# Split rotary tables, silu built from exp and ln, a deferred transpose of the mix and a staged attention numerator in a hybrid encoder layer

## The chip, the cores and the metric

The program runs on the 8 cores of one Trainium2 chip, each core with its own stream of the prompt and two of the running streams. The time is the device time of one execution, in microseconds, of the slowest core. The work of a core is spread over five engines: TensorE (PE, matrix products and transposes; PEld is its weight load), VectorE (DVE), ScalarE (ACT), GpSimd (POOL) and SyncE (SP, which here only issues DMAs). Each engine takes its instructions in the order in which the program gives them; between engines, semaphores make an instruction wait.

## What is computed

One layer of an encoder. Two mixers read the same input projection; their outputs go through one output projection, a residual with layer norm (LN1), a squared-ReLU MLP and a second layer norm.

```
rq, rk, rv, rg, sq, sk, sv = split(x @ w_in)          # 512,512,512,512,512,128,128 columns
rq, rk = rope(rq), rope(rk * 128**-0.5)                # all 128 dims
sq, sk = rope(sq, first 16 dims), rope(sk, first 16 dims)
o    = retention(rq, rk, rv)                           # chunkwise, 4 heads, decaying state S
ret  = silu(rg) * (groupnorm(o) * gn_w)
swa  = softmax over own chunk, two chunks before and a sink logit, of sq.sk / 8, times sv
x    = LN1(ALPHA * x + concat(ret, swa) @ w_out)
y    = LN2(ALPHA * x + relu(x @ w_up)**2 @ w_down)
```

A core has 2048 prompt frames and 2 x 16 sample frames. The sample part has the same steps with a cache in place of earlier chunks.

## The kernel before

The frames are cut into 17 tiles (`NT`): 16 of 128 prompt frames and one of 64 rows for the sample frames. Stage 1 handles the mixers and LN1 tile by tile, stage 2 the MLP over all frames (it is not touched by the change).

Stage 1 is three generators per tile. `front(t)` transposes the input (four fp32 transposes, a copy by ACT into `xT`, four more, a second copy) and makes the six projections `proj(0)` to `proj(5)`, with the banks of PSUM (`PB[1]`, `PB[2]`) taken in turn: q into bank 1, k into 2, v into 1, the gate g into 2, sq into 1, sk and sv into 2. DVE rotates q and k (`rope_ret`) and sq and sk (`rope_swa`); PE transposes the rotated rows in bank 0. `back_prompt(t)` runs retention (`ret_gen`: scores, `scT`, state `S`, group norm, and the product with the gate, `mix_tm`) beside the window attention (`swa_gen`: for each of the two chunks `cc` of a tile and both key groups g, scores, exp into `PT`, the product with the values and a column of ones that gives numerator and denominator in one bank, and the division as exp(-ln(den)) into `swaT`). `out_proj_ln1(t)` multiplies `mixT` and `swaT` with `w_out` (16 matmuls into banks 1 and 2), adds the residual in `yacc` and applies LN1.

While tile t is in `back_prompt`, the generators of `front(t+1)` and, behind it, `out_proj_ln1(t-1)` are stepped in turn with it. The order in which each `I(...)` is reached is the order of its engine's queue; nothing reorders it afterwards. A name in `reads` and `writes` makes a dependency, and two engines that read the same PSUM bank wait for each other too. The gate `gw[p]` that `front(t+1)` makes is used in `back_prompt(t+1)`, a tile later.

The page and the trace name every instruction by line 172, the line that emits it, so instructions are told apart by the tensors in their names (buffer numbers are left out).

Of the kernel before, what the change touches and what calls it, by code (L numbers as in the profile page):

```python
# [253 lines left out]
def build_nc():  # L254
# [46 lines left out]
    with es:  # L301
# [122 lines left out]
        def front(t):  # L424
# [3 lines left out]
            rtb, rtn = rtab[p], "rtab%d" % p  # L428
# [27 lines left out]
            def rope_ret(bank, toff, dst, dname):  # L456
                ps4 = PB[bank][0:Rr, :].rearrange("p (h two i) -> p h two i", h=4, two=2)
                dst4 = dst[0:Rr, :].rearrange("p (h two i) -> p h two i", h=4, two=2)
                cb = rtb[0:Rr, toff:toff + 256].rearrange("p (h i) -> p h i", h=4)
# [2 lines left out]
                I("dve", "tensor_tensor", rt[0][0:Rr], x1, cb, op=ALU.mult, reads=[RB[bank], rtn], writes=[RT[0]])
                I("dve", "tensor_tensor", rt[1][0:Rr], x2, sbb, op=ALU.mult, reads=[RB[bank], rtn], writes=[RT[1]])
                I("dve", "tensor_tensor", rt[2][0:Rr], x2, cb, op=ALU.mult, reads=[RB[bank], rtn], writes=[RT[2]])
                I("dve", "tensor_tensor", rt[3][0:Rr], x1, sbb, op=ALU.mult, reads=[RB[bank], rtn], writes=[RT[3]])
# [501 lines left out]
```

How the kernel before makes its waits and increments, by code:

```python
                def body(eng):  # L168
                    for waits, o in plans[ename]:
                        for key, val in waits:
                            eng.wait_ge(semh(key), val)
                        ins = getattr(eng, o.meth)(*o.args, **o.kw)
                        if o.sem is not None:
                            ins.then_inc(semh(o.sem), 16 if o.is_dma else 1)
                    if ename == "sp":
                        for f in finals:
                            eng.wait_ge(semh(f.sem), f.val)
```

## Time and profile before

| | us |
|---|---|
| median of 2 runs | 1296.84 (1294.12 to 1299.56) |
| the profiled execution | 1295.27 |
| its span on the slowest core, 3 | 1293.7 |
| PE busy / DVE / ACT / POOL in the span | 962.2 / 481.0 / 445.7 / 314.6 |

Start times in the trace are microseconds from the start of the span of core 3. A row of a timeline is "start, length, engine, operation, output <- inputs, shape, how many", and in square brackets how long the engine sat idle before it and what it waited for. The length of several instructions in a row runs from the first start to the last end.

### The profile page before, as it was taken

The numbers are of one execution on the slowest core, as the hardware profiler recorded it, in microseconds if no ns is written. First come the engines' busy times: TensorE is split into PE (matmuls) and PEld (weight loads), VectorE is DVE, ScalarE is ACT, GpSimd is POOL, SyncE is SP. The second block draws the span as 40 slices with busy tenths as digits, with TensorE's granted clock in tenths as the row PEclk, the third lists the DMA queues.
The fourth block names the chain that finished last, engine by engine and source line by source line (L and its number), as shares of the span: only waits on it lengthen the run. The fifth ranks groups of instructions, "written<-read, shape, count | busy, mean of one in ns | idle before, by whom it ended". The sixth has DMA issues, their size and how long they took to land.

```text
span 1293.7 us, 15697 instructions; the slowest of 8 cores (1289.9 to 1293.7 us)
## 1 busy us (share of the span) xinstructions
PE 962.2 (74%) x4838; PEld 450.6 (35%) x4838; DVE 481.0 (37%) x1217; ACT 445.7 (34%) x944; POOL 314.6 (24%) x364
## 2 busy tenths in 40 slices
PE   2667667766766676677643899999998999977862
PEld 0133333333333333333312444444443444423321
DVE  0144555546555554555553222112221221223331
ACT  1254544454454445545422322121111112134222
POOL 7300000000000000000003522252225223286556
PEclk9998888889888888888876999999999999989885
DMA  9931001110110111000017550062008000010111
GB/s 184 161 78 33 20 30 33 33 34 18 34 32 19 33 34 33 18 21 5 9 35 105 101 89 1 1 87 44 1 1 130 1 1 1 1 66 33 50 49 70
DMA packets 29589, 55.93 MB, mean 43 GB/s; under 512 B 4034, under 2 KB 13314, under 8 KB 29506
## 3 DMA queue, kind: packets, MB, share of 16 engines
q0 software_dynamic: 18256, 24.81, 13.4%
q1 hardware_dynamic: 11250, 30.10, 7.3%
q8 instruction: 41, 0.67, 0.2%
q14 instruction: 42, 0.34, 0.1%
HBM read 70.23 MB, written 9.47 MB: 62 GB/s over the span
## 4 chain that ended last, share of the span: by engine, by line
PE 56%; DVE 14%; issue 10%; ACT 10%; DMA 4%; POOL 4%; DVEq 1%; ACTq 0%; POOLq 0%; SPq 0%
PE pb L172 56%; DMA WA<-w_in 4%; DVE rt L172 3%; POOL hT L172 3%; DVE on L172 2%; DVE lst L172 2%; DVE yacc L172 2%; ACT yacc L172 1%; ACT Sg L172 1%; ACT lve L172 1%; ACT rden L172 1%; ACT hr L172 1%; DVE mix_tm L172 1%; DVE scT L172 1%; ACT x1bf L172 1%
## 5 line engine op out<-in xcount | busy, mean ns | idle before, releaser
L172 PE MATMUL pb<-WA,xT 128*128 128x512 bf16 (+2 forms) x816 | 234.2, 441 | 12.2 <-DMA WA<-w_in 10.7
L172 PE MATMUL pb<-x1T,WA 128*128 128x512 bf16 (+1 forms) x1120 | 221.0, 348 | 25.2 <-ACT hr L172 24.3
L172 ACT ACTIVATE hr<-pb 128x512 bf16<-128x512 f32 (+1 forms) x160 | 83.2, 522 | 421.8 <-PE pb L172 378.3
L172 DVE TENSOR_TENSOR yacc<-yacc,pb 128x512 f32<-128x512 f32 (+1 forms) x136 | 93.4, 687 | 352.1 <-PE pb L172 352.0
L172 POOL TENSOR_TENSOR hT<-hr 128x512 bf16<-128x512 bf16 (+1 forms) x160 | 141.4, 893 | 330.2 <-ACT hr L172 330.1
L172 POOL TENSOR_TENSOR gw<-gw,gnw_b 128x512 f32<-128x512 f32 (+1 forms) x17 | 21.5, 1263 | 572.4 <-ACT gw L172 572.4
L172 PE MATMUL pb<-WB,hT 128*128 128x512 bf16 (+1 forms) x544 | 130.7, 398 | 28.9 <-POOL hT L172 28.9
L172 PEld LDWEIGHTS pb<-x1T,WA 128*128 128x128 bf16 x1120 | 96.9, 99 | 139.1 <-issue 38.2
L172 PEld LDWEIGHTS pb<-WA,xT 128*128 128x128 bf16 (+1 forms) x816 | 89.3, 115 | 138.8 <-issue 98.3
L172 DVE TENSOR_TENSOR rt<-pb,rtab_sb 128x256 f32<-128x256 f32 (+5 forms) x272 | 65.6, 303 | 160.6 <-PE pb L172 136.8
L172 PE MATMUL pb<-WA,hT 128*128 128x512 bf16 (+1 forms) x544 | 121.8, 383 | 2.4 <-POOL hT L172 2.4
L172 PEld LDWEIGHTS pb<-WB,hT 128*128 128x128 bf16 (+1 forms) x544 | 55.1, 102 | 102.1 <-issue 45.7
L172 PE MATMUL pb<-identf_sb,xf 128*128 128x128 f32 (+1 forms) x136 | 29.7, 359 | 81.6 <-ACT xT L172 72.4
L172 PEld LDWEIGHTS pb<-WA,hT 128*128 128x128 bf16 (+1 forms) x544 | 53.8, 100 | 67.2 <-issue 6.9
L172 PE MATMUL pb<-ident_sb,mix_tm 128*128 128x128 bf16 (+1 forms) x68 | 9.5, 291 | 85.9 <-DVE mix_tm L172 85.9
L172 ACT CAST v_tm<-pb 128x512 bf16<-128x512 f32 (+1 forms) x17 | 10.0, 586 | 164.4 <-PE pb L172 164.4
L172 ACT ACTIVATE PT<-pb 64x512 bf16<-64x512 f32 (+1 forms) x124 | 56.3, 479 | 10.9 <-PE pb L172 6.6
L172 ACT ACT_TABLE_LOAD x35 | 44.9, 1283 | 26.5 <-DMA sink_f<-sinks 20.8
L172 PEld LDWEIGHTS pb<-identf_sb,xf 128*128 128x128 f32 (+1 forms) x136 | 19.4, 181 | 87.4 <-issue 85.6
L172 DVE BATCH_NORM_STATS2 lst<-yacc 128x6 f32<-128x512 f32 (+1 forms) x68 | 47.1, 693 | 6.6
L172 DVE TENSOR_TENSOR swaT<-pb,rden 64x128 bf16<-64x128 f32 (+1 forms) x136 | 37.7, 277 | 26.0 <-ACT scT L172 7.4
L172 PE MATMUL pb<-sqT,skT 64*64 64x256 bf16 (+1 forms) x190 | 38.6, 338 | 7.5 <-DVE swaT L172 7.5
(119 smaller groups left out, 1066.4 us busy)
## 6 DMA issues: line engine op xcount, KB each, us to landing
rtab_sb<-rtab SPq DMA_DIRECT2D x17, 520.0 KB, 3.7
xf<-xp SPq DMA_DIRECT2D x16, 512.0 KB, 3.8
y_p<-yacc SPq DMA_DIRECT2D x16, 512.0 KB, 2.6
WA<-w_up POOLq DMA_DIRECT2D x28, 256.0 KB, 9.4
WA<-w_in POOLq DMA_DIRECT2D x40, 128.0 KB, 27.0
WA<-w_down POOLq DMA_DIRECT2D x16, 256.0 KB, 20.2
WB<-w_down POOLq DMA_DIRECT2D x16, 256.0 KB, 18.5
WB<-w_out POOLq DMA_DIRECT2D x8, 256.0 KB, 28.9
```

The source lines that it names most:

```text
L172: ins = getattr(eng, o.meth)(*o.args, **o.kw)
```

## The change

- The rotary table of a tile, `rtab` (1040 columns, two buffers), becomes one buffer `rtabm` with the 1024 columns for q and k, loaded anew for the next tile as soon as DVE has rotated k, and two small buffers `rtabs` of 16 columns for sq and sk.
- Silu of the gate was one ACT instruction (and a one-element Ln behind it). Now ACT makes exp(-g), then ln(1 + that), then exp(-that); POOL multiplies by the group norm weight as before; and a new DVE instruction multiplies by g itself, which it reads from bank 2.
- The four transposes of `mix_tm` and the copy into `mixT` move from the end of `groupnorm_and_mix(t)` to the beginning of `out_proj_ln1(t)`, one tile later. They go through bank 0 instead of bank 3; `mix_tm` gets two buffers and `mixT` one.
- The numerator of the window attention is copied by ACT from PSUM into `numS`, and the two products on DVE read `numS` and `rden` (now in partitions 0 to 63).

```diff
+        rtabm = sb1("rtabm_sb", [128, 1024], F32)
+        rtabs = [sb1("rtabs_sb%d" % i, [128, 16], F32) for i in range(2)]
+        numS = [sb1("numS%d" % i, [64, 256], F32) for i in range(2)]
...
             rope_ret(2, 512, k_tm[p], "k_tm%d" % p)
+            if t + 1 < NT:
+                DMA("sp", rtabm[:, :], rtab_d[t + 1][:, 0:1024], writes=["rtabm"])
...
             proj(3, 2)
-            I("act", "activation", gw[p][0:Rr, :], PB[2][0:Rr, :], AF.Silu, reads=[RB[2]], writes=["gw%d" % p])
-            I("act", "activation", lnd[:, 1:2], lnd[:, 0:1], AF.Ln, reads=["lnd"], writes=["lnd2"])
+            gres = "gw%d" % p
+            I("act", "activation", gw[p][0:Rr, :], PB[2][0:Rr, :], AF.Exp, scale=-1.0, reads=[RB[2]], writes=[gres])
+            I("act", "activation", gw[p][0:Rr, :], gw[p][0:Rr, :], AF.Ln, bias=epsc[0:Rr, 2:3], reads=[gres, "epsc"], writes=[gres])
+            I("act", "activation", gw[p][0:Rr, :], gw[p][0:Rr, :], AF.Exp, scale=-1.0, reads=[gres], writes=[gres])
             I("pool", "tensor_tensor", gw[p][0:Rr, :], gw[p][0:Rr, :], gnw_b[0:Rr, :], op=ALU.mult,
-              reads=["gw%d" % p, "gnw_b"], writes=["gw%d" % p])
+              reads=[gres, "gnw_b"], writes=[gres])
+            I("dve", "tensor_tensor", gw[p][0:Rr, :], PB[2][0:Rr, :], gw[p][0:Rr, :], op=ALU.mult, reads=[RB[2], gres], writes=[gres])
...
-            I("dve", "tensor_tensor", mix_tm[0:Rr, :], on[0:Rr, :], gw[p][0:Rr, :], op=ALU.mult,
-              reads=["on", "gw%d" % p], writes=["mix_tm"])
-            for h in range(4):
-                I("pe", "transpose", PBb[3][:, h * 128:h * 128 + Rr], mix_tm[0:Rr, h * 128:(h + 1) * 128], idR,
-                  reads=["mix_tm", "ident"], writes=[RB[3]])
-            I("act", "copy", mixT2[p][:, :, 0:Rr], PBb[3][:, 0:512].rearrange("p (h n) -> p h n", h=4)[:, :, 0:Rr],
-              reads=[RB[3]], writes=["mixT%d" % p])
+            I("dve", "tensor_tensor", mix_tm2[p][0:Rr, :], on[0:Rr, :], gw[p][0:Rr, :], op=ALU.mult,
+              reads=["on", "gw%d" % p], writes=["mix_tm%d" % p])
...
         def out_proj_ln1(t):
             Rr = 64 if t == NTP else 128
+            pp = t % 2
+            for h in range(4):
+                I("pe", "transpose", PBb[0][:, h * 128:h * 128 + Rr], mix_tm2[pp][0:Rr, h * 128:(h + 1) * 128], ident[0:Rr, 0:Rr],
+                  reads=["mix_tm%d" % pp, "ident"], writes=[RB[0]])
+            I("act", "copy", mixT[:, :, 0:Rr], PBb[0][:, 0:512].rearrange("p (h n) -> p h n", h=4)[:, :, 0:Rr],
+              reads=[RB[0]], writes=["mixT"])
+            yield
...
-            rd = rden[64:128, g * 256:(g + 1) * 256]
+            rd = rden[0:64, g * 256:(g + 1) * 256]
             I("act", "activation", rd, PB[sc_a][64:128, 0:256], AF.Ln, reads=[RB[sc_a]], writes=["rden%d" % g])
+            I("act", "copy", numS[g][:, :], PB[sc_a][0:64, 0:256], reads=[RB[sc_a]], writes=["numS%d" % g])
             I("act", "activation", rd, rd, AF.Exp, scale=-1.0, reads=["rden%d" % g], writes=["rden%d" % g])
             yield
-            numv = PB[sc_a][0:64, 0:256].rearrange("p (r2 par q) -> p r2 par q", r2=2, par=2)
+            numv = numS[g][:, :].rearrange("p (r2 par q) -> p r2 par q", r2=2, par=2)
```

What the queues look like around the change, for one tile in the middle of stage 1. PE before, from the projection of v to the out projection (`pb2<-WA,xT 128x512` is the gate, `pb1` behind it sq, `pb2 128x256` sk and sv):

```order
L172 MATMUL pb2<-WA,xT 128x512 x8
L172 MATMUL pb3<-ident_sb,mix_tm 128x128 [waits s_dve]
L172 MATMUL pb3<-ident_sb,mix_tm 128x128 x3
L172 MATMUL pb1<-WA,xT 128x512 x8
L172 MATMUL pb2<-WA,xT 128x256 [waits s_act]
L172 MATMUL pb2<-WA,xT 128x256 x7
...
L172 MATMUL pb0<-ident_sb,sq_tm 64x128 [waits s_dve]
...
L172 MATMUL pb1<-WB,mixT0 128x512 [waits d17,s_dve]
...
L172 MATMUL pb5<-PT,svcx1 128x256 [waits s_act]
```

The same stretch of PE's queue in the changed kernel:

```order
L172 MATMUL pb2<-WA,xT 128x512 x8
L172 MATMUL pb1<-WA,xT 128x512 [waits s_act]
L172 MATMUL pb1<-WA,xT 128x512 x7
L172 MATMUL pb2<-WA,xT 128x256 [waits s_act,s_dve]
L172 MATMUL pb2<-WA,xT 128x256 x7
...
L172 MATMUL pb0<-ident_sb,sq_tm 64x128 [waits s_dve]
...
L172 MATMUL pb0<-ident_sb,mix_tm0 128x128 [waits s_act]
L172 MATMUL pb0<-ident_sb,mix_tm0 128x128 x3
L172 MATMUL pb5<-PT,svcx1 128x256 [waits s_act]
...
L172 MATMUL pb1<-WB,mixT 128x512 [waits s_act,d17,s_dve]
```

The transposes of `mix_tm` have left the place between the gate and sq; the projection of sk and sv now also waits for DVE; and the products with `PT` of the second chunk have come ahead of the out projection, which waits for ACT.

DVE before, from the group norm statistics to the rotation of sq:

```order
L172 BN_AGGR gmv<-gst 128x2 [waits s_dve] x4
L172 TENSOR_SCALAR on<-pb4,gmv,grs 128x128 [waits s_dve,s_act]
L172 TENSOR_SCALAR on<-pb4,gmv,grs 128x128 [waits s_dve] x3
L172 TENSOR_TENSOR mix_tm<-on,gw1 128x512 [waits s_dve,s_pool]
L172 TENSOR_TENSOR swaT1<-pb5,rden 64x2x64 [waits s_act]
...
L172 TENSOR_TENSOR rt0<-pb1,rtab_sb0 128x64 [waits s_pe,s_act]
```

And in the changed kernel:

```order
L172 BN_AGGR gmv<-gst 128x2 [waits s_dve] x4
L172 TENSOR_TENSOR gw0<-pb2,gw0 128x512 [waits s_pe,s_act,s_pool]
L172 TENSOR_SCALAR on<-pb4,gmv,grs 128x128
L172 TENSOR_SCALAR on<-pb4,gmv,grs 128x128 [waits s_dve] x3
L172 TENSOR_TENSOR mix_tm1<-on,gw1 128x512 [waits s_dve]
L172 TENSOR_TENSOR swaT1<-numS0,rden 64x2x64
...
L172 TENSOR_TENSOR rt0<-pb1,rtabs_sb0 128x64 [waits s_pe,s_act,d45]
```

The new product with g (`gw0`, for the next tile) stands between the statistics and the normalisation `on` of the present tile (`gw1` is the present tile's gate).

ACT before, from the second division to the copy of the input (`lve` and `lrs` are LN1's):

```order
L172 ACTIVATE PT2<-pb6 64x256 [waits s_act]
L172 ACTIVATE lve<-lmv,epsc 128x1 [waits s_dve]
L172 ACTIVATE lrs<-lve 128x1 [waits s_act]
L172 ACTIVATE rden<-pb5 64x256 [waits s_pe]
L172 ACTIVATE rden<-rden 64x256 [waits s_act]
L172 ACTIVATE rden<-pb7 64x256 [waits s_pe]
L172 ACTIVATE rden<-rden 64x256 [waits s_act]
L172 CAST xT<-pb0 128x512 [waits s_pe] x2
```

And in the changed kernel:

```order
L172 ACTIVATE PT2<-pb6 64x256 [waits s_act]
L172 COPY mixT<-pb0 128x512 [waits s_pe]
L172 ACTIVATE rden<-pb5 64x256 [waits s_pe]
L172 COPY numS0<-pb5 64x256
L172 ACTIVATE rden<-rden 64x256 [waits s_act]
L172 ACTIVATE rden<-pb7 64x256 [waits s_pe]
L172 COPY numS1<-pb7 64x256
L172 ACTIVATE rden<-rden 64x256 [waits s_act]
L172 ACTIVATE lve<-lmv,epsc 128x1 [waits s_dve]
L172 ACTIVATE lrs<-lve 128x1 [waits s_act]
L172 CAST xT<-pb0 128x512 [waits s_pe] x2
```

The division has moved from behind LN1's two small instructions to ahead of them, and the copy into `mixT` now follows the last `PT`.

## Rows read from the trace of the kernel before

**Rows 1.** Busy time by stretch: length and share, PE, PEld, DVE, ACT, POOL, clock, DMA.

```profile
100.00:640.00 540.00, 375.02 (x1991) 184.78 (x1989) 296.21 (x857) 262.11 (x574) 18.57 (x15) 0.87 0.09 26
```

**Rows 2.** The chain of waits: one place, found again 13 tiles later.

```profile
135.22 5.01 PE pb L172 x14
...
623.66 4.86 PE pb L172 x14
```

**Rows 3.** Timeline of PE, tile 1, tile 9 and the sample tile.

```profile
96.28 1.09 PE L172 MATMUL pb<-identf_sb,xf 128*128 128x128 f32 x4 [1.39 <-ACT xT L172]
...
389.75 0.38 PE L172 MATMUL pb<-WB,swaT 128*128 128x512 bf16 x1
...
396.02 1.08 PE L172 MATMUL pb<-identf_sb,xf 128*128 128x128 f32 x4 [4.02 <-ACT xT L172]
...
398.01 1.59 PE L172 MATMUL pb<-sqT,skT 64*64 64x256 bf16 x6 [0.47 <-DVE swaT L172]
...
416.80 0.58 PE L172 MATMUL pb<-ident_sb,mix_tm 128*128 128x128 bf16 x4 [4.67 <-DVE mix_tm L172]
...
422.68 0.61 PE L172 MATMUL pb<-ident_sb,sq_tm 128*64 128x128 bf16 x8 [0.64 <-DVE rt L172]
...
424.25 1.02 PE L172 MATMUL pb<-WB,mixT 128*128 128x512 bf16 x4 [0.53 <-DVE skT L172]
...
426.83 1.03 PE L172 MATMUL pb<-WB,swaT 128*128 128x512 bf16 x4
...
661.36 1.86 PE L172 MATMUL pb<-WB,swaT 128*128 128x512 bf16 x4 [6.41 <-DVE swaT L172]
```

**Rows 4.** Timeline of ACT, tile 9.

```profile
393.38 0.20 ACT L172 ACTIVATE lrs<-lve 128x1 f32<-128x1 f32 x1
...
395.29 0.59 ACT L172 CAST xT<-pb 128x512 bf16<-128x512 f32 x1
...
413.52 0.20 ACT L172 ACTIVATE grs<-gve 128x4 f32<-128x4 f32 x1
...
415.42 1.28 ACT L172 ACT_TABLE_LOAD   x1
416.72 0.60 ACT L172 ACTIVATE gw<-pb 128x512 f32<-128x512 f32 x1
...
424.47 2.01 ACT L172 ACTIVATE PT<-pb 64x512 bf16<-64x512 f32 x4
```

**Rows 5.** Groups by line of ACT, 0 to 640: count, busy us, mean ns, idle.

```profile
L172 ACT ACT_TABLE_LOAD x33 | 42.3, 1283 | 26.5 <-DMA sink_f<-sinks 20.8 <-PE pb L172 5.1
...
L172 ACT ACTIVATE rden<-pb 64x256 f32<-64x256 f32 x62 | 23.0, 371 | 1.1 <-PE pb L172 0.3
```

**Rows 6.** Timeline of POOL, tile 9.

```profile
417.45 1.27 POOL L172 TENSOR_TENSOR gw<-gw,gnw_b 128x512 f32<-128x512 f32 x1 [36.12 <-ACT gw L172]
```

**Rows 7.** Timeline of DVE, tile 9.

```profile
413.83 1.96 DVE L172 TENSOR_SCALAR on<-pb,gmv,grs 128x128 f32<-128x128 f32 x4 [1.64 <-ACT grs L172]
415.96 0.69 DVE L172 TENSOR_TENSOR mix_tm<-on,gw 128x512 bf16<-128x512 f32 x1 [0.17 <-DVE on L172]
416.68 1.45 DVE L172 TENSOR_TENSOR swaT<-pb,rden 64x128 bf16<-64x128 f32 x4
421.45 0.61 DVE L172 TENSOR_TENSOR rt<-pb,rtab_sb 128x64 f32<-128x64 f32 x4 [3.33 <-ACT sq_tm L172]
```

**Rows 8.** Busy time microsecond by microsecond; the third number from the end is the clock.

```profile
95.00:96.00 1.00, 0.00 (x0) 0.00 (x0) 0.70 (x3) 0.89 (x3) 0.00 (x0) 0.80 0.00 0
...
402.00:403.00 1.00, 1.00 (x4) 0.39 (x3) 0.00 (x0) 0.00 (x0) 0.00 (x0) 0.60 0.06 25
...
416.00:417.00 1.00, 0.20 (x3) 0.23 (x4) 0.93 (x2) 0.99 (x2) 0.00 (x0) 0.72 0.00 0
...
419.00:420.00 1.00, 1.00 (x4) 0.32 (x3) 0.00 (x0) 0.29 (x1) 0.00 (x0) 0.57 0.06 16
```

**Rows 9.** DMA issues: count, size, median us from issue to landing.

```profile
rtab_sb<-rtab SPq DMA_DIRECT2D x17, 520.0 KB, 3.7
```

More of the change, by code:

```diff
@@ L371, in build_nc @@
         on = sb1("on", [128, 512], F32)
-        mix_tm = sb1("mix_tm", [128, 512], BF16)
-        mixT2 = [sb1("mixT%d" % i, [128, 4, 128], BF16) for i in range(2)]
+        mix_tm2 = [sb1("mix_tm%d" % i, [128, 512], BF16) for i in range(2)]
+        mixT = sb1("mixT", [128, 4, 128], BF16)
         PT = sb1("PT", [64, 3, 256], BF16)
@@ L376, in build_nc @@
         rden = sb1("rden", [128, 512], F32)
-        esink = rden[0:1, 0:256].bitcast(BF16)
+        esink = sb1("esink", [1, 512], BF16)
         swaT2 = [sb1("swaT%d" % i, [128, 4, 128], BF16) for i in range(2)]
@@ L395, in build_nc @@
         DMA("sp", xf[0][:, :], xp[0:128, :], writes=["xf0"])
-        DMA("sp", rtab[0][:, :], rtab_d[0], writes=["rtab0"])
+        DMA("sp", rtabm[:, :], rtab_d[0][:, 0:1024], writes=["rtabm"])
+        DMA("sp", rtabs[0][:, :], rtab_d[0][:, 1024:1040], writes=["rtabs0"])
         for (c0, c1) in COLG:
@@ L412, in build_nc @@
         I("pool", "memset", epsc[:, 1:2], LN_EPS, writes=["epsc"])
+        I("pool", "memset", epsc[:, 2:3], 1.0, writes=["epsc"])
         I("pool", "memset", lnd[:, :], 1.0, writes=["lnd"])
@@ L427, in front @@
             p = t % 2
[L428 removed]
+            rts, rtsn = rtabs[p], "rtabs%d" % p
             idR = ident[0:Rr, 0:Rr]
@@ L446, in front @@
             if tn < NT:
-                DMA("sp", rtab[tn % 2][:, :], rtab_d[tn], writes=["rtab%d" % (tn % 2)])
+                DMA("sp", rtabs[tn % 2][:, :], rtab_d[tn][:, 1024:1040], writes=["rtabs%d" % (tn % 2)])
             yield
@@ L458, in rope_ret @@
                 dst4 = dst[0:Rr, :].rearrange("p (h two i) -> p h two i", h=4, two=2)
-                cb = rtb[0:Rr, toff:toff + 256].rearrange("p (h i) -> p h i", h=4)
-                sbb = rtb[0:Rr, toff + 256:toff + 512].rearrange("p (h i) -> p h i", h=4)
+                cb = rtabm[0:Rr, toff:toff + 256].rearrange("p (h i) -> p h i", h=4)
+                sbb = rtabm[0:Rr, toff + 256:toff + 512].rearrange("p (h i) -> p h i", h=4)
                 x1, x2 = ps4[:, :, 0, :], ps4[:, :, 1, :]
[L462 to L465, printed above, removed]
+                I("dve", "tensor_tensor", rt[0][0:Rr], x1, cb, op=ALU.mult, reads=[RB[bank], "rtabm"], writes=[RT[0]])
+                I("dve", "tensor_tensor", rt[1][0:Rr], x2, sbb, op=ALU.mult, reads=[RB[bank], "rtabm"], writes=[RT[1]])
+                I("dve", "tensor_tensor", rt[2][0:Rr], x2, cb, op=ALU.mult, reads=[RB[bank], "rtabm"], writes=[RT[2]])
+                I("dve", "tensor_tensor", rt[3][0:Rr], x1, sbb, op=ALU.mult, reads=[RB[bank], "rtabm"], writes=[RT[3]])
                 I("dve", "tensor_tensor", dst4[:, :, 0, :], rt[0][0:Rr], rt[1][0:Rr], op=ALU.subtract,
@@ L599, in out_proj_ln1 @@
                 for kc in range(8):
-                    lhsT = mixT2[t % 2][:, kc, 0:Rr] if kc < 4 else swaT2[t % 2][:, kc - 4, 0:Rr]
+                    lhsT = mixT[:, kc, 0:Rr] if kc < 4 else swaT2[pp][:, kc - 4, 0:Rr]
                     I("pe", "matmul", PB[bank][0:Rr, :], lhsT=lhsT, rhs=Wo[:, kc, hf * 512:(hf + 1) * 512],
-                      start=(kc == 0), stop=(kc == 7), reads=[("mixT%d" if kc < 4 else "swaT%d") % (t % 2), "wo_%d" % kc], writes=[RB[bank]])
+                      start=(kc == 0), stop=(kc == 7), reads=["mixT" if kc < 4 else "swaT%d" % pp, "wo_%d" % kc], writes=[RB[bank]])
             yield
@@ L642, in swa_chain @@
                 I("dve", "tensor_tensor", swaT2[p][par * 64:(par + 1) * 64, g * 2:(g + 1) * 2, cc * 64:(cc + 1) * 64],
-                  numv[:, :, par, :], rdv[:, :, par, :], op=ALU.mult, reads=[RB[sc_a], "rden%d" % g], writes=["swaT%d" % p])
+                  numv[:, :, par, :], rdv[:, :, par, :], op=ALU.mult, reads=["numS%d" % g, "rden%d" % g], writes=["swaT%d" % p])
             yield
```

15 lines of the change are left out of this document (7 added, 8 removed).

## The prediction

> **What bounds the kernel now.** I read the busy time by stretch first. In the middle of stage 1, 100 to 640 us, PE is busy 375 of 540 us and no other engine reaches 300 [rows 1]: nothing is full, so the time is set by waits. The chain of waits then shows one pattern per tile; from 135.22 to 623.66 the same place comes back 13 times, one period is 37.57 us [rows 2]. Stage 2 is not touched, so I work out one period and multiply by 14 (tiles 1 to 14), then add the two ends.
>
> In tile 9 I follow PE's idle times. It stands still 4.67 us before the transposes of `mix_tm`, which wait for DVE, and 4.02 us before the second four transposes of the input, which wait for ACT's copy; other waits are 0.47 (DVE's `swaT` frees the score banks), 0.64 and 0.53 [rows 3]. The second number to see is the clock. After the 4.67 us the clock falls within 416 to 417 and is back within 419 to 420; after the 4.02 us it is back only within 402 to 403 [rows 8]. So PE ran at 1.2 GHz for about 3.2 us in one place and 6.6 us in the other. An idle of 4 us isn't needed: in tile 1 the clock fell within 95 to 96, while the idle time was 1.39 us, after a stretch of scattered small work [rows 3, 8].
>
> **The change part by part.** Times are those of tile 9; "rotation" is the first `rope_swa` instruction for sq, at 421.45 before [rows 7].
>
> Step A, the gate on DVE. Before, ACT's `grs` ends at 413.72 [rows 4] and DVE begins `on` at 413.83 [rows 7]. In the new queue the product with g stands ahead of `on`, and it needs ACT, then POOL. ACT after `grs`: the four `rden` instructions, which took 413.72 to 415.42 [rows 4]; two `numS` copies, priced as `rden<-pb` of the same shape, 0.37 each [rows 5], of which overlap hides part, so 0.3 to 0.75, I take 0.5; three passes over the gate at 0.60, the row of the one it had [rows 4], with a semaphore's 0.1 between them, 2.0. That gives 417.9. POOL begins 0.13 behind ACT (417.32 to 417.45) and takes 1.27 [rows 4, 6]: 419.3. The product on DVE is priced as `mix_tm`, same shape, 0.69 [rows 7], with 0.13 ahead: 420.1. Only then come `on` and `mix_tm`, 2.85 from 413.83 to 416.68, and `swaT`, 1.45 [rows 7]: the rotation begins at 424.4 instead of 421.45. **+3.0**, bounds 2.5 to 3.5.
>
> What the 4.67 us stall turns into: PE no longer waits for `mix_tm` and goes straight from the gate's projection, done at 412.1, to sq's, done by 414. But the projection of sk and sv writes bank 2, from which DVE reads g at 419.4 to 420.1. PE stands 6 us there: the new wait is longer than the one removed. Queued behind it on PE are the scores of the second chunk and everything up to the out projection; behind the waiting product on DVE are `on`, `mix_tm`, `swaT` and both rotations. Nothing hides it.
>
> Step B, from the rotation to the out projection. Before, 421.45 to 424.25, 2.8 [rows 3, 7]. Now the transposes of `mix_tm`, the products with `PT` and ACT's copy into `mixT` come first, and that copy follows the last `PT`, which ends at 424.47 + 2.01, 5.03 behind the rotation [rows 4]. The copy costs what `xT`'s does, 0.59 [rows 4]: 5.7. **+2.9**; where the clock is low the eight transposes of sq (0.61 [rows 3]) take up to twice as long, so up to +3.4. I take 3.2.
>
> Step C, the clock in the out projection. Its 16 matmuls took 424.25 to 427.86, 3.6 us [rows 3], at the high clock. Now they follow a stall of 6 us, some 3 us of work, and 7 us of scattered transposes and small products that wait in turn for DVE and ACT, the kind of stretch after which the clock fell in tile 1. Bounds: 0 if the clock is up; if it stays low 3.2 us, half of that is lost, +1.6; if 6.6 us, +3.3. I take **+2.4**, between the last two, as the stretch resembles both.
>
> Step D, from the out projection to the next tile's scores. Before, its last matmul ended at 390.13 and the scores began at 398.01: 7.9 [rows 3]. On ACT, `lrs` ended at 393.58 and the `xT` copy began at 395.29, behind the four `rden` [rows 4]. These now run during the out projection, which saves 1.7; and the scores no longer wait 0.47 for `swaT` behind LN1's three long instructions on DVE [rows 3]. **-2.2**. What is late next there is LN1's own chain to `lrs`, 3.45 us, unchanged.
>
> Step E, the clock after that. PE now idles about 3.5 us there, not 4.02; I assume the same 6.6 us at the low clock, so 0; if only 3.2, -1.7.
>
> The rest costs nothing where its cover holds. The large table has one buffer: its load is issued after k's rotation and lands in some 3.7 us [rows 9]; the next q is rotated 30 us later, and if it were late q would wait. On SP only the next tile's small loads are queued behind it. POOL has nothing else: it had idled 36 us [rows 6].
>
> The table loads. Two switches per tile, 1.28 us each (33 in stretch 0 to 640), disappear, as `rden`'s Ln and Exp already alternate without one [rows 4, 5]. `gw` began 0.02 us behind its load [rows 4], so a switch cost 1.3 us and no more. They stood ahead of the gate and ahead of the `mixT` copy, and PE then waited for DVE's `skT`, not for ACT [rows 3]: they were not on the path. The Trainium skill, "ScalarE: Activation LUTs", What ACT_TABLE_LOAD costs, adds a drain of about 1.38 us to each switch, 2.66 in all; by that ACT would be freed of 5.3 us per tile rather than 2.6. The trace doesn't agree: the 0.02 us leaves no room for it.
>
> Sum per tile: 3.0 + 3.2 + 2.4 - 2.2 + 0 = +6.4, bounds 2.5 + 2.9 + 0 - 2.2 - 1.7 = +1.5 and 3.5 + 3.4 + 3.3 - 2.2 = +8.0. Times 14: +90 (+21 to +112). Ends: tile 0 has step A alone, +3; the last prompt tile +6; in the sample tile PE waited 6.41 us for `swaT` behind LN1's long instructions [rows 3], which now come later, and the sample attention no longer queues behind `mix_tm`: about -6. Together +3. The profiled execution took 1295.3, so 1295.3 + 93 = 1388; the median of the runs lies 1.6 above it: **1390**.
>
> **Rivals.** (1) Not slower: the clock stays up. Steps A, B and D add 3.0 + 2.9 - 2.2 = +3.7; if the shorter idle time of 3.5 us keeps the 2.4 GHz for the scores and the two projections after it, half of 6.6 us comes back, and with step C at 0 the period is 37.57 + 0.4: 1297 + 14 x 0.4 + 3 = 1306. It decides in the first microsecond after that idle time. Against it: the clock fell in tile 1 with 1.39 us idle, and a 6 us stall is certain. Half of it (step E pays in part, step C is small) gives +2 to +3 a tile, 1328 to 1345, still slower.
>
> (2) Faster: ACT's switches were the limit all along. Then 33 x 1.28 = 42 us go and 1255 results. For it: PE waits 4.02 us for ACT once per tile. Against it: that wait is for LN1's chain, where no switch stands. By the Trainium skill's figure the same rival would give 33 x 2.66 = 88 us, 1209.
>
> (3) The change doesn't do what it says: the compiler still places switches, now between Exp and Ln, if it chose separate tables. Three a tile, 3.8 us, would all lie in step A: 14 x 3.8 = 53 more, 1443. Against it: Exp and Ln alternate in `rden` now, 62 times, with 33 loads in all.
>
> **How the numbers follow.** My forecast (steps A to D, clock lost in the out projection at least in part, 1350 to 1412) has 0.71; the half-way case of (1), 1328 to 1350, 0.13; (1) in full, 0.07; (2) 0.05, with its weaker forms; (3) and other new waits above 1415, 0.04. The range for 8 in 10 is 1330 to 1415: it takes in the forecast and the half-way case. A measurement of this kernel tells about 2% from no change, so slower begins at 1323. Slower: 0.71 + 0.13 + 0.04 = 0.88, less 0.02 for the tail of the half-way case; same: 0.07 and that 0.02; faster 0.05.
>
> **What would show it.** In the profile after: no `ACT_TABLE_LOAD` in stage 1 but one or two (right table); PE idle about 6 us ahead of the 256-column projection, released by DVE `gw` (step A); DVE idle about 7 us ahead of `gw`, released by POOL; the out projection beginning about 6 us behind the rotation (B) and taking 5 to 7 us at a clock of 0.5 (C); 5.7 us from its end to the scores (D); a period near 44 us. The prediction is wrong if the gate's product is ready when DVE comes to it, or if the clock in the out projection reads 1.0 throughout.

## The result, and the profile after

The changed kernel takes 1370.01 us (median), the one before 1296.04: ratio 1.0567, interval [1.0552, 1.0581]. It is slower by 74 us; 93 were forecast. The profiled execution took 1369.39 us, 74.1 more than that of before.

One stretch first, busy time by stretch (length, PE, PEld, DVE, ACT, POOL, clock, DMA share, GB/s). A tile has the same work for PE as before; in the same 540 us fewer of its instructions fall (1747 for 1991), at a mean clock of 0.74 for 0.87 [rows 1]: more waiting, and more of the work at the low clock. Times in a profile run from the start of the span of its own slowest core, here core 1.

```profile
100.00:640.00 540.00, 363.03 (x1747) 176.44 (x1748) 261.27 (x752) 225.34 (x542) 17.28 (x14) 0.74 0.08 25
```

What was waited for in 100 to 680 us (us in total, times, longest). PE now waits for the gate's product, which waits for POOL: neither of the first two lines is there before.

```profile
DVE gw L172 <- POOL gw L172: 93.5, 13, 7.4
...
PE pb L172 <- DVE gw L172: 84.0, 13, 6.5
...
PE pb L172 <- ACT xT L172: 48.3, 14, 3.6
...
PE pb L172 <- ACT sqT L172: 13.1, 13, 1.0
```

Timeline of PE, one tile (to be laid beside [rows 3]). The scores that begin a period stand at 101.37 and at 704.40, 14 tiles later: 43.07 us a tile in place of 37.57.

```profile
101.37 1.49 PE L172 MATMUL pb<-sqT,skT 64*64 64x256 bf16 x6
...
422.86 1.86 PE L172 MATMUL pb<-WA,xT 128*128 128x256 bf16 x8 [6.46 <-DVE gw L172]
...
428.00 1.03 PE L172 MATMUL pb<-ident_sb,sq_tm 128*64 128x128 bf16 x8 [1.85 <-DVE rt L172]
...
430.27 0.59 PE L172 MATMUL pb<-ident_sb,mix_tm 128*128 128x128 bf16 x4 [1.03 <-ACT sqT L172]
431.23 0.80 PE L172 MATMUL pb<-PT,svcx 64*128 64x256 bf16 x3 [0.38 <-ACT PT L172]
...
433.36 1.89 PE L172 MATMUL pb<-WB,mixT 128*128 128x512 bf16 x4
...
437.17 1.03 PE L172 MATMUL pb<-WB,swaT 128*128 128x512 bf16 x4
...
442.27 0.72 PE L172 MATMUL pb<-identf_sb,xf 128*128 128x128 f32 x4 [3.64 <-ACT xT L172]
...
443.35 1.48 PE L172 MATMUL pb<-sqT,skT 64*64 64x256 bf16 x6
...
704.40 1.48 PE L172 MATMUL pb<-sqT,skT 64*64 64x256 bf16 x6
```

The same tile on DVE [rows 7], and on ACT [rows 4]: `grs` ends at 416.27, but DVE's queue has the gate's product ahead of `on`, so `on` begins at 422.63 and not 0.1 us behind `grs`; the rotation begins at 426.77.

```profile
422.02 0.69 DVE L172 TENSOR_TENSOR gw<-pb,gw 128x512 f32<-128x512 f32 x1 [7.28 <-POOL gw L172]
422.63 1.96 DVE L172 TENSOR_SCALAR on<-pb,gmv,grs 128x128 f32<-128x128 f32 x4
...
426.77 0.62 DVE L172 TENSOR_TENSOR rt<-pb,rtabs_sb 128x64 f32<-128x64 f32 x4
427.30 0.55 DVE L172 TENSOR_TENSOR sq_tm<-rt 128x64 bf16<-128x64 f32 x2
427.80 0.42 DVE L172 TENSOR_TENSOR rt<-pb,rtabs_sb 128x16 f32<-128x16 f32 x4
428.16 0.45 DVE L172 TENSOR_TENSOR sk_tm<-rt 128x16 bf16<-128x16 f32 x2
```

```profile
416.07 0.20 ACT L172 ACTIVATE grs<-gve 128x4 f32<-128x4 f32 x1
...
418.40 0.58 ACT L172 ACTIVATE gw<-pb 128x512 f32<-128x512 f32 x1
...
430.03 2.01 ACT L172 ACTIVATE PT<-pb 64x512 bf16<-64x512 f32 x4
431.94 0.57 ACT L172 COPY mixT<-pb 128x512 bf16<-128x512 bf16 x1
```

POOL [rows 6] comes between ACT's last `gw` and DVE's product:

```profile
420.66 1.26 POOL L172 TENSOR_TENSOR gw<-gw,gnw_b 128x512 f32<-128x512 f32 x1 [41.33 <-ACT gw L172]
```

The clock by the microsecond (third number from the end) [rows 8]: it goes down in the stall and reads 0.50 until the out projection's second half, then falls again behind the wait for `xT`.

```profile
418.00:419.00 1.00, 0.00 (x0) 0.00 (x0) 0.00 (x0) 0.98 (x3) 0.00 (x0) 0.89 0.00 0
...
435.00:436.00 1.00, 1.00 (x4) 0.40 (x3) 0.00 (x0) 0.00 (x0) 0.00 (x0) 0.57 0.00 0
...
442.00:443.00 1.00, 0.73 (x7) 0.70 (x8) 0.94 (x2) 0.13 (x1) 0.00 (x0) 0.84 0.03 8
```

Groups of ACT in 0 to 640 [rows 5]: of 33 table loads one is left.

```profile
L172 ACT COPY numS<-pb 64x256 f32<-64x256 f32 x54 | 19.8, 366 | 1.3
...
L172 ACT ACT_TABLE_LOAD x1 | 1.3, 1283 | 21.3 <-DMA sink_f<-sinks 21.3
```

DMA issues [rows 9]: the single buffer of the large table lands as fast as the two did, and nothing in the list of waits names it.

```profile
rtabm_sb<-rtab SPq DMA_DIRECT2D x17, 512.0 KB, 3.8
```

For all kernels I cut a period by the same four marks, as in the steps of the prediction, and take the mean of tiles 1 to 14 of the profiled execution (starts and ends read from the timelines). E: scores to the end of `grs`; A: from there to the rotation of sq; B: to the out projection; C: its length; D: to the next scores. All in us. Some executions of every kernel are slower, with a lower granted clock on the cores of one die; profiles and ratios are of the others, and for e10, where only two of five were such, the profiled time is given.

| kernel | time | period | E | A | B | C | D |
|---|---|---|---|---|---|---|---|
| before | 1296.04 | 37.57 | 15.68 | 7.48 | 2.88 | 3.62 | 7.91 |
| after | 1370.01 | 43.07 | 15.35 | 10.51 | 6.62 | 5.56 | 5.05 |
| e1 after, Silu back | 1314.78 | 39.10 | 15.40 | 6.30 | 6.62 | 5.63 | 5.15 |
| e2 before, silu alone | 1397.12 | 43.89 | 15.81 | 13.58 | 3.00 | 3.62 | 7.88 |
| e3 before, deferral alone | 1301.23 | 38.37 | 15.40 | 5.67 | 7.07 | 5.09 | 5.15 |
| e4 after, product late | 1340.24 | 41.07 | 15.07 | 6.37 | 8.85 | 5.86 | 4.93 |
| e5 after, gate copied by ACT | 1309.07 | 39.15 | 15.38 | 5.61 | 7.78 | 5.46 | 4.92 |
| e6 after, stall filled | 1380.04 | 43.31 | 15.34 | 10.52 | 6.62 | 5.69 | 5.14 |
| e7 before, staging and split alone | 1302.78 | 37.69 | 15.50 | 7.87 | 2.96 | 3.62 | 7.73 |
| e8 after, gate copied by DVE | 1286.34 | 37.70 | 15.56 | 4.33 | 7.56 | 5.24 | 5.01 |
| e9 before, gate copied by DVE | 1349.08 | 41.30 | 15.38 | 7.82 | 4.83 | 5.39 | 7.89 |
| e10 e6, second wait filled too | 1365.83 (profiled) | 42.38 | 15.24 | 10.52 | 6.13 | 5.55 | 4.94 |
| e11 e8, POOL held back | 1276.11 | 36.83 | 15.23 | 4.32 | 6.50 | 5.71 | 5.07 |
| e12 e11, projection first | 1220.64 | 33.27 | 15.32 | 4.33 | 3.16 | 5.47 | 5.00 |

### The profile page after: what moved, and what is told of

Read it like the earlier page. It is cut to its first block, busy times and chain, and to the rows that moved or that the text cites. A ratio compares the mean times of both kernels' runs of the same rounds, so it can differ in the third digit from the quotient of the medians.

```text
span 1367.9 us, 15729 instructions; the slowest of 8 cores (1362.3 to 1367.9 us)
## 1 busy us (share of the span) xinstructions
PE 996.5 (73%) x4838; PEld 466.2 (34%) x4838; DVE 488.7 (36%) x1234; ACT 435.1 (32%) x991; POOL 314.8 (23%) x365
## 4 chain that ended last, share of the span: by engine, by line
PE 52%; ACT 15%; DVE 14%; issue 9%; POOL 5%; DMA 4%; DVEq 1%; ACTq 0%; POOLq 0%; SPq 0%
PE pb L172 52%; DMA WA<-w_in 4%; DVE rt L172 3%; POOL hT L172 2%; ACT gw L172 2%; DVE lst L172 2%; ACT rden L172 2%; DVE on L172 2%; POOL gw L172 1%; DVE yacc L172 1%; ACT sqT L172 1%; ACT yacc L172 1%; ACT PT L172 1%; DVE swaT L172 1%; ACT lve L172 1%
## 5 line engine op out<-in xcount | busy, mean ns | idle before, releaser
L172 PE MATMUL pb<-WA,xT 128*128 128x512 bf16 (+2 forms) x816 | 228.1, 436 | 114.9 <-DVE gw L172 102.6
L172 PE MATMUL pb<-identf_sb,xf 128*128 128x128 f32 (+1 forms) x136 | 24.9, 314 | 75.8 <-ACT xT L172 66.4
L172 DVE TENSOR_TENSOR rt<-pb,rtabm_sb 128x256 f32<-128x256 f32 (+1 forms) x136 | 48.0, 415 | 53.5 <-PE pb L172 53.5
L172 DVE TENSOR_TENSOR gw<-pb,gw 128x512 f32<-128x512 f32 (+1 forms) x17 | 11.7, 691 | 132.1 <-POOL gw L172 132.1
L172 PE MATMUL pb<-WB,mixT 128*128 128x512 bf16 (+1 forms) x136 | 54.8, 547 | 4.5 <-ACT mixT L172 4.5
L172 ACT ACTIVATE lve<-lmv,epsc 128x1 f32<-128x1 f32 (+1 forms) x34 | 9.9, 291 | 136.7 <-DVE lmv L172 136.7
L172 PE MATMUL pb<-WB,swaT 128*128 128x512 bf16 (+1 forms) x136 | 47.7, 487 | 0.0
L172 PE MATMUL pb<-PT,svcx 64*128 64x256 bf16 (+1 forms) x190 | 41.7, 336 | 7.5 <-ACT PT L172 7.4
```

The costliest lines, as they stand in the source:

```text
L172: ins = getattr(eng, o.meth)(*o.args, **o.kw)
```

## The experiments

The theory: the gate's path (bank 2 held until a product that waits for ACT and POOL, at the head of DVE's queue) makes the loss, and the deferral shifts time among B, C and D. Rivals: ACT's table switches or its total work, the deferral itself, or TensorE's clock after the stall.

**Which part costs.** e1 puts `Silu` and the small Ln back into the changed kernel.

```diff
-            I("act", "activation", gw[p]..., PB[2]..., AF.Exp, scale=-1.0, ...)
-            I("act", "activation", gw[p]..., gw[p]..., AF.Ln, bias=epsc[0:Rr, 2:3], ...)
-            I("act", "activation", gw[p]..., gw[p]..., AF.Exp, scale=-1.0, ...)
-            I("dve", "tensor_tensor", gw[p]..., PB[2]..., gw[p]..., op=ALU.mult, ...)
+            I("act", "activation", gw[p]..., PB[2]..., AF.Silu, ...)
+            I("act", "activation", lnd[:, 1:2], lnd[:, 0:1], AF.Ln, ...)
```

> The changed kernel with the one ACT Silu (and its small Ln) put back; the other three parts stay. Theory (the gate's product on DVE, which waits for ACT and POOL and holds bank 2, makes the loss): the 6.46 us stall of PE ahead of the 256-column projection shrinks to about 4 (bank 2 is free when Silu ends), the rotation of sq comes some 4.2 us earlier per tile, and the time falls to 1290 to 1312. Rival (the deferred transposes, which put the products with PT ahead of the out projection, make the loss): it stays above 1340.

1314.78 us, ratio 1.0129 [1.0110, 1.0147], 3 us above the theory's range: 55 of the 74 us come back, A falls by 4.2. e2 is the opposite, the four lines with a minus in the kernel before.

> The kernel before with only the gate rebuilt from Exp, Ln, Exp, POOL and the product on DVE. Theory: the product stands ahead of on and mix_tm on DVE, and PE waits for mix_tm between the projections of the gate and of sq: its stall of 4.7 us becomes about 10.5, the rotation comes 6.2 us later per tile, 1380 to 1395; this part alone costs more than the whole change. Rival (the loss is elsewhere): below 1330.

1397.12 us, 1.0765 [1.0748, 1.0782], 2 us above the theory's range: alone, the silu costs some 100 us; the period grows by 6.3 us, nearly all of it in A (+6.1). There the immediate transposes of `mix_tm` stand in PE's queue too, and what PE waits for in 100 to 680 us is the same event, later (4.67 us a tile before [rows 3]):

```profile
PE pb L172 <- DVE mix_tm L172: 136.2, 13, 10.7
```

e3 has the deferred transposes alone: the lines with a minus end `groupnorm_and_mix(t)`, those with a plus begin `out_proj_ln1(t)`.

```diff
-            for h in range(4):
-                I("pe", "transpose", PBb[3]..., mix_tm..., idR, ...)
-            I("act", "copy", mixT2[p]..., PBb[3]..., ...)
+            for h in range(4):
+                I("pe", "transpose", PBb[0]..., mix_tm2[pp]..., ident..., ...)
+            I("act", "copy", mixT..., PBb[0]..., ...)
+            yield
```

> The kernel before with only the deferred transposes of the mix (mix_tm in two buffers, transposes and copy at the start of out_proj_ln1). Theory: the 4.7 us stall on mix_tm goes, about 3.5 us remain until Silu has read bank 2, the rotation comes 2 us earlier; the out projection begins 3 to 4 us later behind the rotation, the divisions leave LN1's path (2.2 to 2.8 us); per tile between -1.3 and +1.0, so 1277 to 1310. Rival (the deferral makes the loss): above 1340.

1301.23 us, 1.0032 [1.0019, 1.0045]: about nothing, but made of large terms: A -1.8, B +4.2, C +1.5, D -2.8. PE no longer waits for `mix_tm`, but 3.61 us for ACT's Silu, and the out projection begins 5.8 us behind the transposes of sq:

```profile
421.04 1.03 PE L172 MATMUL pb<-WA,xT 128*128 128x256 bf16 x8 [3.61 <-ACT gw L172]
...
424.20 1.03 PE L172 MATMUL pb<-ident_sb,sq_tm 128*64 128x128 bf16 x8 [0.71 <-DVE rt L172]
...
429.99 1.49 PE L172 MATMUL pb<-WB,mixT 128*128 128x512 bf16 x3 [0.33 <-issue]
```

e7 has the other two parts alone, `numS` and the split tables.

> The kernel before with the staged numerator and the split rotary tables alone (Silu and the immediate mix transposes as before). Nothing is left out. Theory: the two copies add 0.5 us to ScalarE's group behind grs (2 x 0.37 us less overlap), which the mix transposes' 4.67 us wait hides, and give back 0.47 us where the scores waited for swaT: 1290 to 1300 us, no change. Rival (the 13.5 us by which the two parts made the deferred kernel longer, 1314.78 against 1301.23 us, belong to them in any company): 1306 to 1313 us.

1302.78 us, 1.0035 [1.0018, 1.0051]: +0.1 us in the mean period, +0.4 in A against -0.2 in D. Neither expectation is met in full; on top of the deferral the same parts cost more (e1 less e3, 13.5 us, +0.7 a tile). By parts the periods add to +6.3 + 0.8 + 0.1 = 7.2; together they are +5.5, mostly because with `mix_tm` out of PE's queue the silu adds 4.2 to A (after less e1) and not 6.1.

**The product's two costs.** e4 leaves the product where it reads bank 2, but moves it behind `swaT` in DVE's queue.

```diff
-            I("dve", "tensor_tensor", gw[p]..., PB[2]..., gw[p]..., op=ALU.mult, ...)
             yield
+            I("dve", "tensor_tensor", gw[p]..., PB[2]..., gw[p]..., op=ALU.mult, ...)
             proj(4, 1)
```

> The changed kernel with the gate's product on DVE written one step later, behind swaT and ahead of the rotation of sq; nothing else. It tells the two waits of step A apart, DVE's queue and bank 2. If DVE's queue is what counts: the rotation comes 4.0 us earlier, 1312. If bank 2 counts too, as I think: PE still stands 6.46 us, and the transposes of sq, which come behind the projection of sk and sv and the scores on PE, start only 1.9 us earlier: 1338 to 1348.

1340.24 us, 1.0327 [1.0311, 1.0344]. A falls by 4.1 and B grows by 2.2, PE's stall stays 6.47 us: as expected, the queue and the bank both count. e5 frees both: ACT copies g into a part of `xf` that is idle then, and POOL makes the product.

```diff
+            gS = xfp[0:Rr, 0:512]
+            I("act", "copy", gS, PB[2]..., ...)
-            I("act", "activation", gw[p]..., PB[2]..., AF.Exp, scale=-1.0, ...)
+            I("act", "activation", gw[p]..., gS, AF.Exp, scale=-1.0, ...)
...
-            I("dve", "tensor_tensor", gw[p]..., PB[2]..., gw[p]..., op=ALU.mult, ...)
+            I("pool", "tensor_tensor", gw[p]..., gw[p]..., gS, op=ALU.mult, ...)
```

> The changed kernel, but ScalarE first copies the gate's projection out of bank 2 into an SBUF tile that is free then, the exp/ln/exp run on that copy, and GpSimd makes both products; the product on VectorE is gone. Nothing is left out. Theory (bank 2 held until the product on VectorE, and that product ahead of the normalisation in VectorE's queue, make the loss): bank 2 comes free when the copy ends, some 3.7 us earlier than now, so TensorE's stall ahead of the 256-column projection falls from 6.5 to about 2.7 us, and VectorE normalises as soon as grs is there, so the rotation of sq starts 3.5 to 5.5 us earlier. Over 14 tiles that is 49 to 77 us: 1293 to 1321 us, and less if TensorE's clock falls less as well. Rival (the loss is the three activations' own time on ScalarE and the deferred transposes): no more than 1 us per tile comes back, 1356 to 1370 us.

1309.07 us, 1.0096 [1.0079, 1.0113]. The stall is what was expected, and A falls by 4.9, although ACT now passes over the gate four times: 61 us came back, so ACT's total work is not what makes the loss.

```profile
427.82 1.03 PE L172 MATMUL pb<-WA,xT 128*128 128x256 bf16 x8 [2.73 <-ACT xf L172]
```

In e8 DVE makes that copy while it is idle, and the three activations, with POOL's two products, stand behind the cast of sq.

```diff
-            I("act", "copy", gS, PB[2]..., ...)
+            I("dve", "tensor_copy", gS, PB[2]..., ...)
...
             I("act", "copy", sq_tm..., PB[1]..., ...)
+            I("act", "activation", gw[p]..., gS, AF.Exp, scale=-1.0, ...)
+            I("act", "activation", gw[p]..., gw[p]..., AF.Ln, bias=epsc[0:Rr, 2:3], ...)
+            I("act", "activation", gw[p]..., gw[p]..., AF.Exp, scale=-1.0, ...)
```

> The changed kernel, but VectorE copies the gate's projection out of bank 2 as soon as TensorE has it (VectorE is idle then), the exp/ln/exp run on that copy behind the cast of sq, and GpSimd makes both products. Nothing is left out. Theory: the stall ahead of the 256-column projection falls from 6.5 to about 1 us (0.7 us copy and its hand-over), VectorE's normalisation starts about 1 us behind grs in place of 6.5, and the rotation of sq starts 5 to 6.5 us earlier, since the cast of sq no longer stands behind the three activations. 14 x 5.5 to 14 x 7 is 77 to 98 us: 1272 to 1293 us, at or under the time of the kernel before. Rival (what holds the tile is ScalarE's total work, or the deferred transposes, so that the time is given back at the out projection): 1310 to 1340 us.

1286.34 us, 0.9924 [0.9909, 0.9939]: PE's stall ahead of the 256-column projection is gone, A is 6.2 below the changed kernel's, 84 us came back. e9 makes the same edit in the kernel before.

> The kernel before, with the silu alone rebuilt in that cheap form: VectorE copies the gate's projection out of bank 2, ScalarE's exp/ln/exp run on the copy behind the cast of sq, GpSimd makes both products; no deferred transposes, no staged numerator, one rotary table as before. Nothing is left out. Theory: the stall ahead of the 256-column projection falls from 4.67 to about 1 us and the table switches (2.6 us per tile on ScalarE) are gone; the rotation of sq starts 2.5 to 4 us earlier than in the kernel before: 14 x 2.5 to 14 x 4 is 35 to 56 us, 1240 to 1261 us. Rival (the mix transposes in the bank shared with the scores, and the out projection, take it back): 1285 to 1300 us, no change.

1349.08 us, 1.0407 [1.0392, 1.0423]: both expectations missed. One table load is left there as well, yet it is 53 us slower than before. A doesn't fall, since PE still waits for `mix_tm` ahead of sq's projection (100 to 640 us); the expectation had put that wait of 4.67 us ahead of the 256-column projection, where the copy of the gate would have ended it.

```profile
PE pb L172 <- DVE mix_tm L172: 61.6, 13, 5.0
```

So with the immediate transposes the removal of the switches, together with the rebuilt silu, gives nothing back in A. Alone the cheap silu (the gate copied out first) is a loss and the deferral gains nothing (+4 us, e3); with both, and with the staging and the split tables, e8 is 10 us faster than the kernel before. B grew by 2.0, in part by what e11 shows, and C by 1.8.

**POOL beside DVE.** In e8 the rotations' last steps, which read and write SBUF alone, take 1.42 and 1.36 us; in the changed kernel they took 0.55 and 0.45. Timeline of DVE, then of POOL:

```profile
417.54 0.62 DVE L172 TENSOR_TENSOR rt<-pb,rtabs_sb 128x64 f32<-128x64 f32 x4
418.07 1.42 DVE L172 TENSOR_TENSOR sq_tm<-rt 128x64 bf16<-128x64 f32 x2
419.41 0.44 DVE L172 TENSOR_TENSOR rt<-pb,rtabs_sb 128x16 f32<-128x16 f32 x4
419.76 1.36 DVE L172 TENSOR_TENSOR sk_tm<-rt 128x16 bf16<-128x16 f32 x2
```

```profile
418.12 1.29 POOL L172 TENSOR_TENSOR gw<-gw,gnw_b 128x512 f32<-128x512 f32 x1 [35.35 <-ACT sk_tm L172]
419.55 1.26 POOL L172 TENSOR_TENSOR gw<-gw,xf 128x512 f32<-128x512 f32 x1
```

e11 lets POOL wait until sk is rotated: its two products move from behind the activations to behind `rope_swa` of sk.

```diff
-            I("pool", "tensor_tensor", gw[p]..., gnw_b..., reads=[gres, "gnw_b"], ...)
+            I("pool", "tensor_tensor", gw[p]..., gnw_b..., reads=[gres, "gnw_b", "sk_tm"], ...)
```

> The version with VectorE's copy of the gate, and GpSimd's two products held back until VectorE has rotated sk (one wait more on GpSimd, nothing else moved). Nothing is left out. Theory (the rotations took 1.42 us where they take 0.55, and 1.36 where they take 0.45, because GpSimd's two products ran at the same time): the four groups of the rotation take 2.0 us again in place of 3.8, and the out projection starts 1.2 to 1.8 us earlier per tile: 14 x 1.2 to 14 x 1.8 is 17 to 25 us, 1261 to 1269 us. Rival (the rotations are slow for another reason, or the sums behind them hold the out projection): 1282 to 1288 us, no change.

1276.11 us, 0.9825 [0.9805, 0.9845]. The steps are back at their length, B falls by 1.1; C gives 0.5 back. That is 10 us by the medians, 12 by the periods (14 x 0.87), where 17 to 25 were expected.

```profile
410.17 0.54 DVE L172 TENSOR_TENSOR sq_tm<-rt 128x64 bf16<-128x64 f32 x2
...
411.02 0.46 DVE L172 TENSOR_TENSOR sk_tm<-rt 128x16 bf16<-128x16 f32 x2
```

**The clock in the out projection.** e6 gives PE work in the 6.5 us stall.

```diff
+            if 1 <= t < NTP:
+                for kc in range(24):
+                    I("pe", "matmul", PB[3][0:Rr, :], lhsT=xT..., rhs=Win[:, kc % 8, 0:512], ...)
             proj(5, 2)
```

> The changed kernel with 24 matmuls of 512 columns into a bank that nothing reads then, issued by TensorE in prompt tiles 1 to 15 ahead of the 256-column projection, where it stalls for 6.5 us. They add work that the kernel doesn't need and change no result. 24 x 0.23 us at the full clock is 5.4 us, so they fit into the stall. Theory (the low clock in the out projection comes from the idle stretch ahead of it and costs 0.5 to 2.5 us per tile): the rotation of sq starts as before, the granted clock in the stretch of the out projection is higher, and the run takes 1335 to 1361 us. Rival (the clock falls because of the scattered transposes and scores just ahead of the out projection, or the out projection's speed is not on the path): 1365 to 1380 us, the clock there as before.

1380.04 us, 1.0639 [1.0618, 1.0660], the upper edge of the rival's range. The clock (third number from the end) fell later, in PE's wait of 3.34 us for the rotation, and C stays at 5.7:

```profile
424.00:425.00 1.00, 0.00 (x0) 0.00 (x0) 0.79 (x4) 0.00 (x0) 0.00 (x0) 0.64 0.00 0
```

Of the 10 us by which e6 is slower than the changed kernel, 3 lie in the 14 tiles (43.31 for 43.07).

e10 fills that wait too, with 14 more ahead of the transposes of sq.

> The changed kernel with both idle stretches of TensorE ahead of the out projection filled: the 24 matmuls of 512 columns ahead of the 256-column projection, and 14 more ahead of the transposes of sq, where it waits 3.3 us for the rotation (14 x 0.216 us is 3.0 us). They add work that changes no result. Theory (the granted clock in the transposes, the sums and the out projection is set by that second idle stretch, since with the first alone filled it fell behind 424 us and not before): the clock stays at 1.0 up to the out projection, which takes 3.6 us in place of 5.5, and the rotation-to-projection stretch falls by 0.5 to 1 us: 14 x 2 to 14 x 3 is 28 to 42 us less than with the first stretch alone filled (1380 us), 1338 to 1352 us. Rival (the scattered small matmuls with their waits of 0.4 to 1 us drop the clock whatever stands ahead of them): 1372 to 1385 us, the out projection still 5 us or longer.

Ratio 1.0519 [1.0492, 1.0545], the profiled execution 1365.83 us; by the ratios some 15 us less than e6 (0.012 x 1297), not the 28 to 42 expected. The clock held through both waits and fell in the scattered stretch itself:

```profile
423.00:424.00 1.00, 0.62 (x9) 0.33 (x6) 0.37 (x3) 0.90 (x3) 0.00 (x0) 1.00 0.00 0
424.00:425.00 1.00, 0.23 (x4) 0.24 (x4) 0.17 (x1) 1.00 (x2) 0.00 (x0) 1.00 0.09 8
425.00:426.00 1.00, 0.42 (x5) 0.23 (x3) 0.00 (x0) 0.91 (x3) 0.00 (x0) 0.81 0.00 0
...
431.00:432.00 1.00, 1.00 (x4) 0.30 (x2) 0.44 (x1) 0.00 (x0) 0.00 (x0) 0.50 0.00 0
432.00:433.00 1.00, 1.00 (x5) 0.43 (x4) 0.24 (x1) 0.00 (x0) 0.00 (x0) 0.78 0.00 0
```

C is 5.55 again: with both waits filled the projection is no faster.

**The projection first.** e12 is e11 with the deferred transposes (`mix_tr`, bank 0) and their copy into `mixT` (`mix_cp`) made earlier, so that the out projection stands directly behind the transposes of sk and ahead of the sums, and with a step more ahead of the layer norm so that ACT's divisions precede it.

```diff
             proj(4, 1)
+            if t >= 2:
+                mix_tr(t - 2)
             I("act", "copy", sq_tm..., PB[1]..., ...)
+            if t >= 2:
+                mix_cp(t - 2)
...
                 I("dve", "tensor_tensor", ysl, ysl, PB[1 + hf]..., op=ALU.add, ...)
+            if t + 2 < NT:
+                yield
```

> The version with the gate copied by VectorE and GpSimd's products held back, and in it the deferred mix transposes moved: TensorE makes those of the tile before ahead of the 256-column projection (ScalarE copies them behind the cast of sq), so that the out projection stands directly behind the transposes of sk again, ahead of the sums; the division's Ln/copy/Exp stay ahead of the layer norm's on ScalarE. Nothing is left out. Theory (the deferral lengthens the way from the rotation to the out projection, 2.9 to 6.5 us, and the projection itself, 3.6 to 5.7 us, because transposes, their copy and the sums stand ahead of it, the latter slowing TensorE's clock): both go back to some 2.9 and 3.6 us while the 4.6 us behind the projection stay: 14 x 5 to 14 x 5.7 is 70 to 80 us less than 1276 us, 1196 to 1206 us. Rival (the clock falls in any case after the wait for the rotation, so that the projection stays 5 us or more, and the sums behind it lengthen the way to the next scores by 2 us): 14 x 1 to 14 x 2, 1248 to 1262 us.

1220.64 us, 0.9412 [0.9392, 0.9433], faster than both kernels. B falls to 3.16 and D stays at 5.00, as the theory says; C stays at 5.5, as the rival says. The gain, 55 us, lies between the two. PE waits 3.12 us for the rotation there, and the projection begins at the low clock (it reads 0.50 in 413 to 414):

```profile
412.81 0.87 PE L172 MATMUL pb<-ident_sb,sq_tm 128*64 128x128 bf16 x8 [3.12 <-DVE sq_tm L172]
...
414.54 1.86 PE L172 MATMUL pb<-WB,mixT 128*128 128x512 bf16 x4 [0.54 <-DVE skT L172]
```

```profile
413.00:414.00 1.00, 1.00 (x10) 0.62 (x7) 0.36 (x3) 0.75 (x3) 0.39 (x1) 0.50 0.00 0
```

In the kernel before, PE has the same transposes of sq and sk ahead of the projection, but behind a wait of 0.64 us [rows 3], and the clock there is still 1.00:

```profile
423.00:424.00 1.00, 0.56 (x8) 0.26 (x5) 0.37 (x3) 0.95 (x3) 0.00 (x0) 1.00 0.21 21
```

That points to the long wait as what keeps C long in e12; no run shortened this wait alone.

## Why the prediction was right, step by step

The prediction named the mechanism: a new wait of 6 us in the place of the one removed (6.46 measured, released by the gate's product), DVE held by POOL (7.28 us, 7 said), and a period near 44 us (43.07). Measured against forecast, per tile:

- **Step A**, +3.0: measured +3.03. e4, e5 and e8 take the two costs apart and show that they are the product's.
- **Step B**, +3.2, bound 3.4: measured +3.74. The step failed in what ends last. The `mixT` copy ends at 432.51, 5.7 behind the rotation, as worked out; but the projection began at 433.36, behind PE's own sums (431.23 to 433.36), which took 2.1 us at half the clock. The price of the sums at that clock was left out.
- **Step C**, +2.4: measured +1.94, within 0 to 3.3. It rested on the 6 us stall and the stretch of small work together, and neither is needed: the clock fell in the stall (after), in the 3.34 us wait for the rotation once the stall was filled (e6), and in the stretch of small work once both were (e10); C was 5.56, 5.69 and 5.55. In e12, with the sums and the mix transposes out of the way, C stayed at 5.47, behind a 3.12 us wait. By the granted clock the two stretches that the prediction reads as 3.2 and 6.6 us are 3.1 and 6.8, which moves the bounds by 0.1.
- **Step D**, -2.2: measured -2.86. In the tile shown `lrs` still ends 3.45 behind the projection; `xT`'s copy begins with it and not 1.71 later, and the 0.47 for `swaT` is gone, as foreseen. What was left out are the second four input transposes, 0.72 us in place of 1.08, since the clock now falls only while they run (0.84 in 442 to 443).
- **Step E**, 0: measured -0.33, within its bounds; it alternates from tile to tile, 15.0 and 15.7.

The sum is +5.50 in place of +6.4: 14 x 0.9 = 13 us. That B's excess (+0.5) and C's shortfall (-0.5) cancel is luck. The other 6 us are the ends: -2.9 in place of +3. Up to tile 1's scores +3.65 was measured (+3 forecast); from tile 15's scores to the end of the span -6.5, where +6 and -6 had been set against each other. The +6 came out: +7.6 from tile 15's scores to the end of tile 14's out projection. The -6 was too small: -13.7 from there to the sample tile's `sqT,skT` scores, where PE's 6.41 us for `swaT` gave way to 3.61 for `mixT` and its 11.11 us for the sample's `mix_tm` are gone.

The rivals: (1) needed the clock up in the out projection; C refutes it. Its other half came true in small part: behind the shorter idle time the clock held until 442.7, which is worth the 0.36 us of the transposes in D. (The upper end of its half-way case is 1297 + 14 x 3 + 3 = 1342, not 1345.) (2) is refuted: the switches are gone and the kernel is slower, also where nothing is deferred (e9, 53 us). Every version without them has the rebuilt silu, so what the switches cost by themselves was not measured. (3) is refuted by the count, one load in 640 us. By the Trainium skill, "ScalarE: Activation LUTs", Table sets: the hidden batching unit, one set holds both exp and ln; the trace agrees with this one load.

"The rest costs nothing" was not tested by itself: e7 has the split tables together with the staged numerator, whose two copies step A prices at 0.5 us. The two parts cost 0.12 us a tile and some 5 us in all (0.0035 x 1297), and 13.5 us on top of the deferral (e1 less e3); which of the two it was stays open, and no wait for a table shows.

## What to carry to other kernels

An instruction that reads PSUM late holds its bank until then: copy the value out with whatever engine is idle at that moment (0.69 us here) and let the slow chain run on the copy. Where two waits end at one place, taking one away shows little; look for the other before judging the edit (e3 gained nothing and e9 lost, e8 with both gained). The deferred step paid here once it stood ahead of a wait of PE's and not at the head of its consumer: that, with the divisions' order, was worth 55 us between e11 and e12.

## What the runs showed of the hardware

In e8 DVE's products of two SBUF tensors took longer while POOL's products ran (1.42 us for 0.55, 1.36 for 0.45), and with POOL held back they did not (e11). A product with an operand in PSUM kept its 0.62 us in e5, although it ran wholly beside POOL's:

```profile
430.58 0.62 DVE L172 TENSOR_TENSOR rt<-pb,rtabs_sb 128x64 f32<-128x64 f32 x4 [1.30 <-ACT sk_tm L172]
```

```profile
430.08 1.26 POOL L172 TENSOR_TENSOR gw<-gw,gnw_b 128x512 f32<-128x512 f32 x1 [36.40 <-ACT gw L172]
```

The Trainium skill, "SBUF — State Buffer", Who interferes with whom, says that a VectorE instruction with two SBUF inputs contends with a GpSimd instruction that reads SBUF; the trace of e8 agrees: the second product of `sq_tm` began behind POOL's start (418.4 against 418.12) and ended at 419.49, 0.08 behind POOL's end at 419.41.

The granted clock fell from 1.0 to 0.5 in e10 within 425 to 426, after a stretch of transposes and small products in which PE was busy 0.62, 0.23 and 0.42 of a microsecond; it came back only within 432 to 433, near the end of the out projection.
